# Order of mix splitting, draining and weight splitting in an RWKV input stage

**Trace summary.** How to read it: one execution, slowest core, us unless ns; L and a number is a source line. 1 busy time by engine, 2 the same in 40 slices (tenths; PEclk the granted TensorE clock), 3 DMA queues, 4 the chain that set the end, 5 groups by cost and what they waited for, 6 DMA issues and landing times. The chain is left out here.

```text
span 3150.5 us, 56647 instructions
## 1 busy us (share of the span) xinstructions
PE 2901.7 (92%) x24856; PEld 2338.8 (74%) x24856; DVE 1480.1 (47%) x2303; ACT 1241.5 (39%) x2080; POOL 452.8 (14%) x341
## 2 busy tenths in 40 slices
PE   6799999699999999898889998997999999599999
PEld 5687556588877888775578887776888888478887
DVE  2432775533444333536553344965555554254343
ACT  3222564422333222325443233754455554343232
POOL 1101452000000000112100000004344443100000
PEclk9898999899999999999999999998999999799999
DMA  4121002132223222232122222220000000222221
GB/s 164 59 94 67 15 1 74 62 112 107 94 81 107 87 107 94 76 121 69 66 94 95 95 104 76 99 75 15 5 7 7 7 7 5 107 87 97 98 100 67
DMA packets 38821, 228.84 MB, mean 73 GB/s; under 512 B 4352, under 2 KB 8448, under 8 KB 15024
## 3 DMA queue, kind: packets, MB, share of 16 engines
q1 hardware_dynamic: 32576, 201.34, 17.8%
q0 software_dynamic: 6000, 23.87, 2.2%
HBM read 220.93 MB, written 4.26 MB: 71 GB/s over the span
## 5 line engine op out<-in xcount | busy, mean ns | idle before, releaser
L428 DVE TENSOR_TENSOR weights_lo<-ring,weights_hi 128x1024 fp32r<-128x1024 f32 x340 | 418.8, 1233 | 704.2 <-ACT weights_hi L421 704.0
L421 ACT ACTIVATE weights_hi<-ring 128x1024 fp32r<-128x1024 f32 x364 | 382.0, 1053 | 637.1 <-PE bank L558 378.7
L477 PE MATMUL bank<-h_hi,weights_hi 128*128 128x512 f32 x512 | 206.8, 404 | 53.9 <-DVE weights_lo L428 33.0
L478 PE MATMUL bank<-h_lo,weights_hi 128*128 128x512 f32 x512 | 205.1, 401 | 0.0
L479 PE MATMUL bank<-h_hi,weights_lo 128*128 128x512 f32 x512 | 204.5, 399 | 0.0
L477 PE MATMUL bank<-mlp_h_hi,weights_hi 128*128 128x512 f32 x512 | 200.8, 392 | 2.0 <-DVE mlp_h_lo L771 2.0
L478 PE MATMUL bank<-mlp_h_lo,weights_hi 128*128 128x512 f32 x512 | 200.4, 391 | 0.0
L479 PE MATMUL bank<-mlp_h_hi,weights_lo 128*128 128x512 f32 x512 | 200.2, 391 | 0.0
L556 PE MATMUL bank<-weights_hi,mlp_p_hi 128*128 128x512 f32 x512 | 199.4, 389 | 0.0
L558 PE MATMUL bank<-weights_hi,mlp_p_lo 128*128 128x512 f32 x512 | 199.2, 389 | 0.0
L557 PE MATMUL bank<-weights_lo,mlp_p_hi 128*128 128x512 f32 x512 | 199.2, 389 | 0.0
(11 more groups left out here) (482 smaller groups left out, 6274.4 us busy)
## 6 DMA issues: line engine op xcount, KB each, us to landing
ring<-in_w_m SPq DMA_DIRECT2D x64, 1024.0 KB, 4.5
ring<-in_w_mb SPq DMA_DIRECT2D x24, 1024.0 KB, 4.5
ring<-in_w_fi SPq DMA_DIRECT2D x22, 1024.0 KB, 4.6
ring<-in_w_fo SPq DMA_DIRECT2D x10, 1024.0 KB, 4.8
ring<-in_w_a SPq DMA_DIRECT2D x7, 1024.0 KB, 4.8
attn_bias<-scratch POOLq DMA_DIRECT2D x16, 448.0 KB, 4.5
ring<-in_w_rg SPq DMA_DIRECT2D x5, 1024.0 KB, 4.9
ring<-in_w_v SPq DMA_DIRECT2D x4, 1024.0 KB, 14.6
```

The lines of the kernel that those rows point to most:

```text
L421: act.e.activation(halves(g, s)[0], raw, ACT.Copy).then_inc(*act.up("act_unit_high", ("high", s)))
L428: lane.e.tensor_tensor(lo, raw, hi.bitcast(F32), ALU.subtract).then_inc(*lane.up(f"{lane.name}_unit_low", ("low", s)))
L477: pe.e.matmul(ps[:, :], hi, xh, start=k == 0, stop=False, skip_group_check=True)
L478: pe.e.matmul(ps[:, :], hi, xl, start=False, stop=False, skip_group_check=True)
```

**Old kernel.**

| what | value |
|---|---|
| median of 3 runs | 3154.54 us (3152.2 to 3154.82) |
| profiled execution, time | 3152.2 us |
| profiled execution, span | 3150.5 us |
| PE busy | 2901.7 us, 92% of the span |
| PEld (weight loads) busy | 2338.8 us, 74% |
| DVE busy | 1480.1 us, 47% |
| ACT busy | 1241.5 us, 39% |
| POOL busy | 452.8 us, 14% |

**Reference program.**

```python
dx_p = jnp.pad(h, ((0, 0), (1, 0), (0, 0)))[:, :-1] - h
dx_n = jnp.pad(h, ((0, 0), (0, 1), (0, 0)))[:, 1:] - h

def mix(c):
    return h + dx_p * mu_prev[c] + dx_n * mu_next[c]

xw, xa, xg = mix(1), mix(4), mix(5)
r = mix(0) @ w_r          # 1024 x 1024, as are w_k and w_v
k = mix(2) @ w_k
v = mix(3) @ w_v
...
for d in range(2):
    ... xw @ w1[d] ... xa @ a1[d] ... xg @ g1[d]   # narrow: 64, 64 and 128 columns
```

**Patch.** In ScalarE's loop the high half of the wide mix `i` is moved ahead of the drain of block `i - 1` and of the unit rounded with it; the three first high halves of the small mix are moved into the last round, ahead of the drain of block 6. In VectorE's loop the low half of the wide mix `i - 1` is moved ahead of the low half of the unit. What each instruction computes is unchanged, and so is TensorE's order.

```diff
@@ act_rwkv_in
         for i in range(NB):
             if i + 1 < NB:
                 act_mix_owns(g, act, c, i + 1)
+            if wide is not None:
+                act_mix_high(g, act, wide, i)
+            if i == NB - 1:
+                for k in range(3):
+                    act_mix_high(g, act, small, k)
             if i:
                 act_wide_block(g, act, c, i - 1)
                 if c == 3:
                     early(first, i - 1)
-            if wide is not None:
-                act_mix_high(g, act, wide, i)
-        for k in range(3):
-            act_mix_high(g, act, small, k)
         act_wide_block(g, act, c, NB - 1)
         if c == 3:
             early(first, NB - 1)
@@ dve_rwkv_in
                 dve_mix_sum(g, dve, small, i)
             if wide is not None and i < NB:
                 dve_mix_sum(g, dve, wide, i)
+            if wide is not None and i:
+                dve_mix_low(g, dve, wide, i - 1)
             if i == NB:
-                if wide is not None:
-                    dve_mix_low(g, dve, wide, NB - 1)
                 for k in range(3):
                     dve_mix_low(g, dve, small, k)
             if i and wide_unit(name, i - 1) is not None:
                 low_unit(g, dve, wide_unit(name, i - 1))
-            if wide is not None and 0 < i < NB:
-                dve_mix_low(g, dve, wide, i - 1)
             if c == 3 and i == 0:
                 dve_scan_set(g, dve)
             if c == 3 and i:
```

**Predicted.** TensorE sets the time in the RWKV input stage (5.44 us a block), but late units would now hold it up. 12.3 + 8.2 + 4 = 24.5 us of loss gave 3179 us, range 3170 to 3186.

**After the run.** Slower: a run takes 0.65% more time than it did.

| | before | after |
|---|---|---|
| median of 4 runs | 3154.68 us (3152.2 to 3156.38) | 3175.91 us (3172.47 to 3176.3) |
| span of the profiled execution | 3150.5 us | 3174.7 us |
| PE busy | 2901.7 us | 2907.7 us |
| DVE busy | 1480.1 us | 1481.1 us |
| ACT busy | 1241.5 us | 1240.8 us |

The ratio is 1.0065, with a 95% interval of 1.0048 to 1.0083: slower by 21.2 us in the medians. The instructions are the same, and each engine's busy time is the same to 0.2%. TensorE's busy time is 6.0 us longer; the other 18.2 us of the 24.2 us by which the span grew are idle time of TensorE.

What follows compares the result with a forecast made beforehand.

Steps and rivals of the forecast that it cites:

- The round: First two RWKV input passes: ScalarE and VectorE become a closed chain of about 6.26 us per round, instead of 4.63.
- The first pass: RWKV input stage: units arrive 1.3 us late, then 0.8 later per block; small product starts 12.3 us late.
- The pause: TensorE before the small products, 9 to 10 us: small low halves follow a unit behind three small high halves (1.6 us).
- The second pass: RWKV input stage: blocks hold; small product starts near 2081.7, not 2072.7; about 8.2 us after a smaller inner wait.
- The third pass: RWKV input stage's last pass, which prepares no mix for a next wide product: should hold.
- The clock: Both TensorE pauses, 9 to 10 us, should lower its clock, costing about 2 us each, an estimate.
- The waits inside the narrow products: One inner wait shrinks in the second pass's small product, by 0.8 us; none was forecast to shrink in the first.
- The sum: RWKV input stage: 12.3 us first pass, 8.2 second pass and 4 for the clock make 24.5 us.
- The other side: Small products start at once, units not falling behind; waits of 2.14 and 1.49 us go: about 3150 us; faster 0.02.

**Why the prediction was right.**

The main cause: ScalarE's wait for the wide mix's sums of the current round was put ahead of the drain and the weight unit. VectorE makes those sums, and then it needs that unit before it can go on to the next ones. So the two engines, which had overlapped, took turns: a round over both grew from 4.63 to 6.25 us, more than the 5.44 us that TensorE needs for a block, and the stage grew by 23.35 us. With only the position of that wait undone (the high half taken one round later, everything else as changed) the kernel took 3149.98 us, ratio 0.9995 (0.9986 to 1.0005), where the whole change had 1.0065. With that wait moved alone, and nothing else of the change, it took 3181.19 us, ratio 1.0094.

- The round. Forecast from the durations of the kernel before as a closed chain of 6.26 us (sums 2.97, high half 0.54, drain 0.48, unit high 1.05, unit low 1.14, hand-overs); measured 6.25. On ScalarE the new idle time of 2.97 us ends at VectorE's sum, on VectorE the new 1.53 us ends at ScalarE's unit: two engines that each wait for the other in turn, with TensorE short of work, is what a closed chain looks like in a timeline. The Trainium skill, Trainium Architecture — The Big Picture, section Inside one NeuronCore, says that every engine has its own instruction stream and that they synchronize only through semaphores; what the traces show fits that, in that the same instructions in another order gave rounds of 4.63 us before, 6.25 us with the whole change and 6.85 us with ScalarE's wide high half moved alone.

- The first pass. Forecast: the narrow product starts 12.3 us later; measured 12.35, against the stage's first matmul. That the two agree so closely is partly luck, for two small misses cancel. The last block ended 4.9 us later and not 4.5: unit three (counted from nought) made TensorE 1.7 us late where 1.3 was forecast, and each of the next four 0.8 us more, as forecast. The pause behind it grew from 2.14 to 9.55 us, by 7.4 us where 7.8 was forecast.

- The pause. It was forecast that the small low halves would be queued on VectorE behind a unit that had itself to wait for three small high halves on ScalarE. In the whole change with that unit put behind them on VectorE, the two pauses shrank by about 4.1 us each and the stage by 5.7 us. So about a quarter of the stage's 23.35 us is a false dependence: the narrow product does not read that unit.

- The second pass. Forecast: its blocks hold and the narrow product starts 9.0 us later, less 0.8 for a smaller inner wait; measured, the start came 9.03 us later, and no block waited for a unit. Its unit three had been ready 5.9 us before its block began; after the change it was ready 4.2 us before, and unit seven still 0.9 us before. The slower rounds used up that slack without a wait of TensorE.

- The third pass was forecast to hold; it changed by 0.01 us.

- The clock. Forecast: both pauses lower it, at about 2 us each. The granted clock fell to 0.50 in both, and the price was about right: TensorE's busy time from the first matmul of a narrow product to its drain rose from 6.32 to 8.30 us in the first and from 6.27 to 8.51 us in the second. The Trainium skill, TensorE: Matmul & The Clock Gate, section What's actually happening, gives two levels, 1.2 GHz when idle and 2.4 GHz when busy; the trace agrees, with 0.50 and 1.00 granted.

- The waits inside the narrow products, the term that was clearly mis-sized. They were forecast to shrink by 0.8 us in the second product and not at all in the first. In the kernel before the longest of each were

```profile
2025.25 0.47 PE L2197 MATMUL bank<-mix_small_hi,weights_hi 128*128 128x512 f32 x1 [0.61 <-DVE mix_small_lo L771]
...
2076.49 0.48 PE L2197 MATMUL bank<-mix_small_hi,weights_hi 128*128 128x512 f32 x1 [1.49 <-DVE mix_small_lo L771]
```

In all, TensorE stood idle inside them for 0.77 and 1.63 us before, and for 0.00 and 0.14 us after. So the first product took only 1.21 us more (8.30 against 7.09) and the second 0.75 us more (8.65 against 7.90): 1.96 us in all, where the forecast's terms make 3.2. The likely reason is that slower matmuls come later to the halves that they used to wait for; no run shows it by itself.

- The sum. 24.5 us were forecast for the stage; it grew by 23.35 us in the profiled executions, and nearly all of the difference lies in the waits inside the narrow products. The medians differ by 21.2 us (3175.91 against 3154.68); executions of each kernel differ among themselves by about 4 us, so the last 2 us are not assigned to anything.

The other side, a gain by small products that start at once, needed that the units not fall behind. With VectorE's edit alone the units did not fall behind, and the first narrow product's wait fell from 2.14 to 1.52 us: that is all that this idea holds, a stage shorter by 0.53 us, which the time of the whole kernel cannot resolve (ratio 0.9994, 0.9985 to 1.0003).

**What to carry to other kernels.**

When two in-order engines feed each other in a loop, moving an instruction moves its wait too, and delays all that stands behind it; draw the loop across both engines and add it up, for a round that was gapless at 4.63 us became 6.25 us with not one instruction more. If a consumer has to stand early in the round, let it take the previous round's result: the same order with the high half one round late cost nothing (ratio 0.9995, 0.9986 to 1.0005). And before putting work ahead of a queue, ask who waits for what is behind it: here a weight unit that nobody needed yet held up three low halves that TensorE stood waiting for.

**What the runs showed of the hardware.**

An earlier restart of TensorE need not bring its clock back earlier. With the unit put behind the small low halves the pauses were 5.45 and 4.76 us, and the granted clock fell to 0.50 as it did with 9.55 and 8.87 us in the whole change. In the first pass the product that so restarted 4.1 us sooner ran at 0.50 for 8.6 us, with a wait of 0.78 us inside, against 4 to 6 us for the one that restarted later; it gained only 2.0 us by its end. In the second pass both took 4 to 6 us, and the earlier restart gained 3.7 us. With ScalarE's wide high half moved alone, the second product began at 2102.83 us and ran at 0.50 for only about 3 us (0.54 from 2104 to 2106 us, 1.00 behind it), an estimate from these rows. Why the times differ stays open.

A lower clock need not make a product longer by as much as its matmuls. In the whole change the matmuls of the two narrow products took 2.0 and 2.2 us more, and the products 1.2 and 0.75 us more, because waits inside them went.
